# Convolution output slots in plain float32, interleaved with memory slots one by one

**Profile.** How to read it: one execution, slowest core, us unless ns; L and a number is a source line. 1 busy time by engine, 2 the same in 40 slices (tenths; PEclk the granted TensorE clock), 3 DMA queues, 4 the chain that set the end, 5 groups by cost and what they waited for, 6 DMA issues and landing times.

```text
span 1588.4 us, 34403 instructions
## 1 busy us (share of the span) xinstructions
PE 1481.2 (93%) x13994; PEld 1404.4 (88%) x13994; DVE 813.8 (51%) x1216; ACT 453.5 (29%) x718; POOL 522.6 (33%) x342
## 2 busy tenths in 40 slices
PE   5999999999888899989899988789999999999997
PEld 4999999989767899976799987369999999999997
DVE  5489999873897766345434423337322122211248
ACT  4322223343562223413222213222333122211221
POOL 3455453024011000002455530036444344543542
PEclk9999999999999999989999999999999999999999
DMA  4222227223343110226232334532122222222123
GB/s 151 76 71 75 79 68 111 72 81 114 119 137 88 18 15 15 64 73 229 90 132 78 121 119 171 199 128 79 56 77 80 76 70 79 66 80 79 66 80 106
DMA packets 78240, 146.44 MB, mean 92 GB/s; under 512 B 43777, under 2 KB 48513, under 8 KB 75713
## 3 DMA queue, kind: packets, MB, share of 16 engines
q1 hardware_dynamic: 70928, 128.08, 25.5%
q0 software_dynamic: 4496, 16.78, 3.1%
q10 hardware_dynamic: 2720, 0.20, 0.1%
HBM read 127.97 MB, written 15.09 MB: 90 GB/s over the span
## 4 chain that ended last, share of the span: by engine, by line
PE 29%; issue 21%; POOL 11%; DVE 4%; ACT 2%; SPq 1%; DMA 1%; POOLq 0%; DVEq 0%; ACTq 0%; PEldq 0%
PE ps L442 11%; PE ps L553 10%; POOL wlo L420 9%; PE ps L361 2%; POOL hdl L2116 2%; PE ps L2337 1%; DMA kc<-in_kc 1%; SPq L567 1%; PE ps L2257 1%; SPq L576 1%; PE ps L2281 0%; PE ps L2346 0%; ACT pex L1482 0%; DVE ht L1989 0%; PE ps L2394 0%
## 5 line engine op out<-in xcount | busy, mean ns | idle before, releaser
L420 POOL TENSOR_TENSOR wlo<-raw,whi 128x1024 fp32r<-128x1024 f32 x142 | 364.9, 2570 | 483.9 <-ACT whi L409 483.7
L409 ACT ACTIVATE whi<-raw 128x1024 fp32r<-128x1024 f32 x150 | 158.2, 1054 | 301.6 <-PE ps L442 275.6
L442 PE MATMUL ps<-fnl,whi 128*128 128x320 f32 x704 | 161.2, 310 | 0.0
L442 PE MATMUL ps<-fnh,wlo 128*128 128x320 f32 x704 | 161.0, 310 | 0.0
L442 PE MATMUL ps<-fnh,whi 128*128 128x320 f32 x704 | 161.0, 310 | 0.0
L442 PE MATMUL ps<-xnl,whi 128*128 128x320 f32 x672 | 155.5, 313 | 4.0 <-POOL wlo L420 4.0
L442 PE MATMUL ps<-xnh,whi 128*128 128x320 f32 x672 | 153.8, 310 | 0.0
L442 PE MATMUL ps<-xnh,wlo 128*128 128x320 f32 x672 | 153.8, 310 | 0.0
L442 PEld LDWEIGHTS ps<-xnl,whi 128*128 128x128 f32 x672 | 113.2, 189 | 6.2 <-POOL wlo L420 4.5
L442 PEld LDWEIGHTS ps<-fnl,whi 128*128 128x128 f32 x704 | 118.4, 189 | 0.2
L442 PEld LDWEIGHTS ps<-fnh,wlo 128*128 128x128 f32 x704 | 118.2, 188 | 0.0
(11 more groups left out here) (376 smaller groups left out, 3031.5 us busy)
## 6 DMA issues: line engine op xcount, KB each, us to landing
raw<-in_slots SPq DMA_DIRECT2D x158, 512.0 KB, 3.4
mem_w<-in_slots POOLq DMA_DIRECT2D x16, 512.0 KB, 4.1
kc<-in_kc SPq DMA_DIRECT2D x4, 2048.0 KB, 8.4
vc<-in_vc SPq DMA_DIRECT2D x8, 1024.0 KB, 8.9
xin<-in_x SPq DMA_DIRECT2D x4, 640.0 KB, 8.1
tmp_g<-tmp POOLq DMA_DIRECT2D x8, 320.0 KB, 2.5
tmp_m<-pr POOLq DMA_DIRECT2D x8, 320.0 KB, 3.0
m1t<-tmp_m SPq DMA_DIRECT2D x1, 2560.0 KB, 12.9
```

Source lines behind the costliest of these rows:

```text
L409: nc.scalar.activation(whi[s][:].rearrange("p a b -> p (a b)"), raw[s][:], ACT.Copy).then_inc(S["w_hi"], 1)
L420: on.tensor_tensor(wlo[s][:].rearrange("p a b -> p (a b)"), raw[s][:], whi[s][:].rearrange("p a b -> p (a b)").bitcast(F32), ALU.subtract) ...
L442: last = nc.tensor.matmul(cut(ps[s], h, n), a[:, k, :], b[:, k, h * w:(h + 1) * w], start=(k == 0 and q == 0), stop=(k == k_tiles - 1 and ...
```

**Old kernel.**

| | before |
|---|---|
| median of 3 runs | 1592.52 us |
| profiled execution, its span | 1590.12 us, 1588.4 us |
| TensorE busy in the span | 1481.2 us, 93% |
| VectorE busy in the span | 813.8 us, 51% |
| last gate product starts | 396.26 us |
| first, last VectorE product of the preparation start | 401.09 us, 478.50 us |
| conv slot, 24 fp32r matmuls, when undisturbed | 399.41 to 403.2 us |
| memory slot, 16 matmul records, when undisturbed | 3.45 us |

**Reference program.**

```python
c = silu(layernorm(depthwise_conv(u)))
conv_out = c @ p["w_o_conv"]                      # 512 -> 1024
r, k, v, wd, ad, gd = split(shifted projection)
w_log = -softplus(-(w0 + tanh(wd) @ w_up)) - 0.5  # decay, per tile of 128 channels
a = sigmoid(a0 + ad @ a_up); kk = normalized(k * k_k)
merged = gates[:, :D] * conv_out + gates[:, D:] * rwkv_out
mk, mv = rms(mem) @ w_k_mem, rms(mem) @ w_v_mem   # 256 memory rows
h = h + swiglu(rms(h))                            # the norm ahead of it is touched too
```

**Patch.** The conv slots are multiplied once in plain float32 from the loaded weights (`mem_w[0]`, `mem_w[1]`) and the unsplit conv output `cv`; the copies and subtractions for them are gone. One conv slot stands in each tile (slot 0 ahead of tile 0), and memory slots 0 to 3 stand in tiles 1, 3, 5 and 7. The memory tile is fetched after the first conv result is stored, and scaled in tiles 0 and 1. GpSimd clears and casts the spread table after the last gate and not ahead of the last two weight splits. The two conv sums stand at other places in the gate slots, the loads of `lw` and `smask` eight slots earlier, and the norm ahead of the feed-forward part three steps later.

```diff
-            dense(pe, "gate", xnh, xnl, part=(8, 2), inside=lambda s, k: conv_mean() if (s, k) == (0, 1) else None)
-            dense(pe, "gate", xnh, xnl, part=(10, 2), inside=lambda s, k: conv_variance() if (s, k) == (0, 4) else None)
+            dense(pe, "gate", xnh, xnl, part=(8, 2), inside=lambda s, k: conv_mean() if (s, k) == (1, 0) else None)
+            dense(pe, "gate", xnh, xnl, part=(10, 2), inside=lambda s, k: conv_variance() if (s, k) == (1, 0) else None)
...
                 for k in range(CT):
-                    if c == 0:
-                        pe.wait_ge(S["cl_ready"], k + 1)
-                    for q, (a, b) in enumerate(((whi[s], cl), (whi[s], ch), (wlo[s], ch))):
-                        for h in range(2):
-                            last = nc.tensor.matmul(cut(ps[2], h), a[:, k, :], b[:, k, h * HALF:(h + 1) * HALF],
-                                                    start=(k == 0 and q == 0), stop=(k == CT - 1 and q == 2))
+                    for h in range(2):
+                        last = nc.tensor.matmul(cut(ps[2], h), mem_w[s][:, P * k:P * k + P], cv[:, k, h * HALF:(h + 1) * HALF],
+                                                start=(k == 0), stop=(k == CT - 1))
...
             low_rank(0)
+            conv_slot(0)
             for j in range(DT):
...
                 last.then_inc(S["rnb_ready"], 1)
+                if j % 2:
+                    memory_slot(pe, j // 2, memory_bank(j // 2))
                 if j:
                     pe.wait_ge(S["prep_dve"], 9 * (j - 1) + 5)
                     head_sum(j - 1, p_rk, S["bonus_used"])
-                if j < 4:
-                    conv_slot(2 * j)
                 if j + 1 < DT:
                     low_rank(j + 1)
-                if j < 4:
-                    conv_slot(2 * j + 1)
-                else:
...
-                    memory_slot(pe, j - 4, memory_bank(j - 4))
+                    conv_slot(j + 1)
...
# SyncE
             sp.dma_start(smask[:], io["smask"]).then_inc(S["lw_in"], 16)
+            load_slots(sp, COUNT["gate"][0] - 8, COUNT["gate"][0])
             load_slots(sp, COUNT["gate"][0], COUNT["conv"][0])
...
+            sp.wait_ge(S["lw_in"], 32)
             sp.wait_ge(S["pr_zero"], 6)
             for r in (0, 32):
                 sp.dma_start(spread_f[r:r + 16, :], io["erow"]).then_inc(S["lw_in"], 16)
-            load_slots(sp, COUNT["conv"][0], COUNT["orwkv"][0])
+            n0 = COUNT["conv"][0]
+            for c in range(DT):
+                sp.wait_ge(S["mm_done"], n0 + c + 1 if c >= 2 else n0 + 1)
+                sp.dma_start(mem_w[c % 2][:, 0:DC], io["slots"][n0 + c][:, 0:DC]).then_inc(raw_in[c % 2], 16)
...
# ScalarE
-                if j < 3:
-                    conv_high(act, c0 + 2 * j + 2)
-                if j == 4:
-                    scaled_memory(range(4, DT))
-                if j > 4:
-                    memory_evict(act, j - 5, memory_bank(j - 5))
+                if j < 2:
+                    scaled_memory(range(4 * j, 4 * j + 4))
                 if j + 1 < DT:
                     low_rank(j + 1)
                     rate_factor(j + 1)
-                if j < 3:
-                    conv_high(act, c0 + 2 * j + 3)
-                if j == 3:
-                    scaled_memory(range(4))
+                if j in (2, 4, 6):
+                    memory_evict(act, j // 2 - 1, memory_bank(j // 2 - 1))
...
# VectorE
-                if 1 <= j <= 4:
-                    gated_conv(2 * j - 1)
-                    if j < 4:
-                        conv_low_weight(dve, n0 + 2 * j + 1)
+                if j:
+                    gated_conv(j)
...
-                if j < 4:
-                    gated_conv(2 * j)
+                if j == 0:
+                    gated_conv(0)
...
-                if j < 3:
-                    conv_low_weight(dve, n0 + 2 * j + 2)
...
# GpSimd
+            for j in range(8):
+                s = j % 2
+                if j < 7:
+                    lo_part(pool, 0, n0 + 9 + j)
+                await_(pool, psum_free[s], (n0 + j) // 2 + 6)
+                pool.dma_start(io["g2"][j:j + 1, :, :].rearrange("a p n -> (a p) n"), tmp[s][:, 0:NT]).then_inc(g2_out[s], 16)
+            await_(pool, S["cs_ready"], CT)
+            nc.gpsimd.memset(spread_f[:], 0.0).then_inc(S["pr_zero"], 1)
+            await_(pool, S["lw_in"], 64)
+            nc.gpsimd.tensor_copy(spread[:], spread_f[:]).then_inc(S["pr_zero"], 1)
             n0 = COUNT["conv"][0]
             for c in range(DT):
                 s = c % 2
-                if c == 6:
-                    pool.wait_ge(S["w_lo"], n0 + DT)
+                if c == 1:
+                    pool.wait_ge(S["w_lo"], n0)
                     pool.dma_start(memg[:], io["mem"]).then_inc(S["mem_moved"], 16)
+                    memory_load(pool, 0)
+                    memory_load(pool, 1)
                 await_(pool, psum_free[s], (n0 + c) // 2 + 2)
                 pool.dma_start(io["m1"][c:c + 1, :, :].rearrange("a p n -> (a p) n"), pr[s][:, 0:NT]).then_inc(m1_out[s], 16)
...
-                          inside=lambda s, k: norm_pe(pe, 3, n3_bufs) if (s, k) == (0, 4) else None)
+                          inside=lambda s, k: norm_pe(pe, 3, n3_bufs) if (s, k) == (0, 7) else None)
```

More of the change, by code:

```diff
@@ L132, in program @@
         xnf = [at(f"xnf{s}", V_O + 10240 + s * 2560, [P, NT]) for s in range(2)]
-        ch = at("ch", W_O + T20, [P, CT, NT], F32R)
-        cl = at("cl", B_O + T20 // 2, [P, CT, NT], F32R)
+        cv = at("cv", W_O + T20, [P, CT, NT])
         spread_f = at("spread_f", W_O + T20 + 4 * CT * NT, [48, D])
@@ L321, in program @@
             lora_tanh conv_step late_step conv_done mean_ready centred square_ready square_summed var_ready dev_ready inv_ready
-            cn_ready cs_ready ch_ready cl_ready stored lw_in
+            cn_ready cs_ready ct_ready stored lw_in
             rn_ready z_ready tz_ready kf_ready rnb_ready e_ready prep_dve bonus_in
@@ L345, in memory_store, with memory_buffer @@
             pool.dma_start(io[("mk", "mv")[m // DT]][:, m % DT, :], mem_out[:]).then_inc(S["mem_moved"], 16)
+        def memory_buffer(m):
+            return 2 + m % 2 if m < 4 else m % 4
         def memory_load(pool, m):
-            if m >= 4:
-                await_(pool, S["mem_done"], m - 3)
-            pool.dma_start(mem_w[m % 4][:], io["slots"][SLOTS["mk"][0] + m]).then_inc(mem_w_in[m % 4], 16)
+            n0, b = COUNT["conv"][0], memory_buffer(m)
+            if m < 2:
+                await_(pool, S["mm_done"], n0 + 2)
+            elif m in (4, 5):
+                await_(pool, S["mm_done"], n0 + m + 5)
+            else:
+                await_(pool, S["mem_done"], m - 1 if m < 4 else m - 3)
+            pool.dma_start(mem_w[b][:], io["slots"][SLOTS["mk"][0] + m]).then_inc(mem_w_in[b], 16)
         def memory_slot(pe, m, out):
-            pe.wait_ge(mem_w_in[m % 4], 16 * (m // 4) + 16)
+            b = memory_buffer(m)
+            pe.wait_ge(mem_w_in[b], 16 * len([n for n in range(m + 1) if memory_buffer(n) == b]))
             if m >= 1:
-                pe.wait_ge(S["mem_evicted"], m - 1 if m not in (9,) else m)
+                pe.wait_ge(S["mem_evicted"], m if m < 4 or m == 9 else m - 1)
             for k in range(DT):
@@ L360, in memory_slot @@
                     pe.wait_ge(S["mem_scaled"], k + 1)
-                last = nc.tensor.matmul(out, mem_w[m % 4][:, P * k:P * k + P], memg[:, k, :], start=(k == 0), stop=(k == DT - 1))
+                last = nc.tensor.matmul(out, mem_w[b][:, P * k:P * k + P], memg[:, k, :], start=(k == 0), stop=(k == DT - 1))
             last.then_inc(S["mem_done"], 1)
@@ L371, in memory_bank @@
         def memory_bank(m):
-            if m < 8:
-                return ps[2 if m < 4 else 1][:, 512 * (m % 2):512 * (m % 2) + NMEM]
-            b = 1 if m == 8 else m % 2
+            if 4 <= m < 8:
+                return ps[1][:, 512 * (m % 2):512 * (m % 2) + NMEM]
+            b = 1 if m < 4 or m == 8 else m % 2
             return ps[3][:, 512 * b:512 * b + NMEM]
@@ L386, in load_slots @@
                         .then_inc(raw_in[s], 16)
[L388 to L401, removed]
         def hi_part(act, i, m, first=False):
@@ L1157, in _ @@
                     .then_inc(S["history_in"], 16)
-            load_slots(sp, 4, COUNT["gate"][0])
+            load_slots(sp, 4, COUNT["gate"][0] - 8)
             sp.wait_ge(S["u_ready"], CT + 1)
@@ L1332, in _ @@
                 act.wait_ge(S["cn_ready"], 2 * j + 2)
-                nc.scalar.activation(up[:, j, 0:NT], acc[:, j, :], ACT.Tanh).then_inc(S["ch_ready"], 1)
+                nc.scalar.activation(up[:, j, 0:NT], acc[:, j, :], ACT.Tanh).then_inc(S["ct_ready"], 1)
             rwkv_gate(4)
             gate_high(6)
-            for j in range(CT):
-                act.wait_ge(S["cs_ready"], j + 1)
-                nc.scalar.activation(ch[:, j, :], acc[:, j, :], ACT.Copy).then_inc(S["ch_ready"], 1)
             rwkv_gate(5)
```

(64 more changed lines are left out.)

**Outcome.** Run time stayed within half a per cent, up by 0.49%.

The changed kernel takes 1596.59 us (median of 10 runs, 1594.77 to 1598.53), beside 1589.78 us for the kernel before in the same comparison (10 runs, 1582.88 to 1593.45). The ratio is 1.0049, with a 95% interval of 1.0033 to 1.0066: slower by half a per cent, where 1588.5 us had been forecast.

A forecast was written before the change was run, and what follows sets the result against it. TensorE was taken to bound the gates and VectorE the preparation's eight tiles before the change, TensorE the pairs from tile 2 after it. Terms -9 +7 +1 -3 gave about 4 us faster: 1588.5 us, range 1581 to 1596.

The forecast's parts named there:

- The gates' term (-9): Gates: moving the conv sums and the spread table removes TensorE waits and slow matmuls behind them; 9 us gained.
- The other part of the term: Gates: TensorE no longer loses 2.17 us to a GpSimd weight split behind the spread table, plus about 1.6 us slow matmuls.
- The norm's term (-3): Later norm: TensorE's 2.1 us wait for its squares and the slow matmuls after it go; 3 us gained.
- The head's term (+7): Preparation's start: table and first conv weights come after the last gate; first p_kk at 13 us, not 5.9; 7 us lost.
- The tiles' term (+1): First p_kk to last product: late memory tile slows tiles 0 and 1, later pairs take 17 us; stays near 77 us.
- The case for the other side: Preparation: shared queues, late start and two TensorE waits slow tiles 0 and 1; 8 us more, 1597 us; slower: 0.15.

**Why the prediction was wrong.**

The forecast was 1588.5 us, about 4 us faster, from a sum of four terms: -9 in the gates, +7 at the head of the preparation (from the first low-rank product, at the end of the gates, to the first p_kk, the VectorE product that reads the spread norms), +1 in its eight tiles, -3 at the later norm. Measured was 1596.59 us, a ratio of 1.0049 (1.0033 to 1.0066) to the kernel before, and 6.8 us more by the medians. In the profiles the four terms came to -5.1, +7.5, +4.4 and +0.3. So three steps failed: twice a wait that was moved was counted as gone (gates and norm), and the loss in the tiles was put too low.

**Main cause of the slowdown, shown.** Two things that the preparation needs at its start are asked for too late. (1) GpSimd clears and casts the spread table after the last gate, and SyncE loads the first conv weights behind the table in the same queue; the first p_kk moved from 5.85 to 13.34 us after the last gate. (2) GpSimd asks for the memory tile after the first conv store, and ScalarE, which scales it ahead of the second tile's tanh, waited 17.89 us for it; tile 0 grew from 10.56 to 17.47 us. With both put earlier, and everything else as in the change, the kernel took 1583.60 us: 13.0 us less than the changed kernel, and a ratio of 0.9951 (0.9933 to 0.9969) to the kernel before.

The table and the conv weights alone gave 5.1 us in the stretch from the gates' second half to the end of the preparation, the memory tile alone 7.25, both 14.1. That both gave 1.7 us more than the two added up is no more than such stretches differ between single profiles: the head took 13.34 us in the changed kernel, 14.90 with the memory tile alone fetched earlier, and 14.51 in a run that changed neither.

**The gates' term (-9) failed first: 5.1 us came.** The prediction counted the old wait for the conv sum (3.6 us, with 1.6 more for the slow matmuls behind it) as gone once the sum was put later. It was traded. The later mean let VectorE centre later and ScalarE square later (from 339.20 us; 336.66 before). ScalarE, in order, made the tanh of the ninth gate and the high part of a coming weight only after those squares; GpSimd then made that weight's low part from 345.45 to 347.80, and TensorE waited 2.57 us for it, with the granted clock at 0.83 of full speed, between the levels of 1.2 and 2.4 GHz, in the 9.8 us that follow:

```profile
339.20 2.88 ACT L1319 ACTIVATE up<-acc 128x640 f32<-128x640 f32 x4 [6.63 <-DVE acc L1665]
...
343.39 0.71 ACT L1308 ACTIVATE tmp<-ps 128x640 f32<-128x640 f32 x1
343.99 1.05 ACT L403 ACTIVATE whi<-raw 128x1024 fp32r<-128x1024 f32 x1
...
347.86 0.61 PE L436 MATMUL ps<-xnl,whi 128*128 128x320 f32 x2 [2.57 <-POOL wlo L414]
```

With the two sums put back at their old places the wait of 3.55 us came back, that of 2.57 us went, and this half of the gates was only 0.95 us longer. The other part of the term held: against the kernel before, the kernel with the sums put back was 4.1 us shorter there (64.66 against 68.78), where 3.8 us had been counted for the table's leaving the gates. The table need not have left them, though: back among the gates, but cleared ahead of the last weight split and cast behind it, it left this half at 63.66 us, as in the changed kernel.

**The norm's term (-3) failed the same way, by the trace; no run changed it alone.** TensorE no longer waits 2.1 us for the squares; it waits 2.4 us for a weight split a little later, for ScalarE makes that weight's high part (at 1125.89 us) only behind a tanh that needs the finished norm. From the first matmul of the dense part ahead of the norm (1048.25 us before, 1055.34 after) to VectorE's second feed-forward product (1138.89, 1146.31) the kernel before took 90.64 us and the changed one 90.97; the experiments, with the same code there, took 89.45 to 92.52. The waits of TensorE show the new one (window 1048 to 1140 us of the changed kernel):

```profile
PE ps L436 <- POOL wlo L414: 2.4, 1, 2.4
```

**The head's term (+7) was right.** 13 us from the last gate to the first p_kk were forecast, 13.34 measured, and the mechanism was the one named. TensorE waited 4.40 us for the conv weights and then ran the first conv slot in 6.21 us and not 4.57; the granted clock of the head was 0.87. The table itself was cast by 399.72 us, before TensorE came to it at 405.64: it cost time by holding up the weights behind its load. With the table and the weights early the head took 7.24 us; the 1.4 us left above the 5.85 of before go with the conv slot that now stands ahead of tile 0.

**The tiles' term (+1) was too small: it was +4.4** (81.2 us from the first p_kk to the end of the last product, 76.8 before). The mechanism was the one forecast, a late memory tile that holds up ScalarE; the sum was off. 6 us lost in tile 0, several in tile 1 and 17 us for each later pair were to make 77 us. Counted from the old lengths of the two tiles (10.56 and 12.57) these terms make over 80; they make 77 only if each of the two is counted from half a pair, as 14.5 and some 11.5 us.

- Tile 0 took 17.47 us, one chain: 5.7 us from its p_kk until GpSimd, behind the first conv result, asked for the memory tile, 6.5 until it landed, 1.6 for the scaling, and 3.6 through the next tile's tanh and scan. TensorE's clock did not set this length, for TensorE itself waited 2.66 us for that tanh.
- Tile 1 took 13.13 us. Its memory slot stood still for 3.09 us until ScalarE had scaled the other four tiles; with the memory tile fetched earlier this wait was gone, and tile 1 took 10.33.
- A later pair took 17.65 us and not 17, with 4.57 us for a float32 conv slot and 3.72 for a memory slot where 4.3 and 3.5 had been put. Tiles 2 to 7 were still 3.1 us faster than before, as forecast (50.63 us; three pairs of 17 make 51).

**The case for the other side** was given 15% and named 1597 us: that the late start and two long TensorE waits leave it slow through tiles 0 and 1, for 8 us more in the preparation. The waits and the slow clock came, but the preparation cost only 3.9 us more than the sum had, and the gates and the norm some 7. That it names the measured time is luck in part: it counted from 1592.52 us, and the kernel before took 1589.78 in the comparison. That the memory tile and the weights share the queues mattered little: the tile landed in 6.5 us, 5.9 before.

The page "PSUM — Partial Sum Buffer" of the Trainium skill, section "Engine vs sequencer instructions", says that the queues of ScalarE, VectorE and GpSimd are strict FIFO. This trace agrees: the tanh of tile 1, whose product was long done (its matmuls ended by 408.52), began at 420.10, directly behind the scaling that had waited for the memory tile.

**What to carry to other kernels.**

When work that only fills gaps (here the memory projection) is moved forward, move its loads forward first, and look at what stands behind its wait in every in-order engine; fetching the memory tile earlier made tile 0 shorter by 6.0 us (17.47 to 11.52). A load that waits for another engine's result holds up the loads behind it in its queue: here the conv weights behind the table, for 4.40 us of waiting on TensorE. A wait of TensorE taken out of a pipeline is worth its length only if the engines that fed it have slack: taking out one of 3.6 us gave 1 us here. Follow the producer's next duties one slot further before counting the gain.

**What was not expected of the hardware.**

A cast on VectorE of 160 elements per partition took 5.54 us in the changed kernel and 0.24 us before. It lasted from 345.27 to 350.81 us; GpSimd ran two weight splits in that time, ending at 347.80 and 350.70, and the cast ended right behind the second.

```profile
345.27 5.54 DVE L1671 CAST rnh<-rnq 128x160 fp32r<-128x160 f32 x1
```

```profile
345.45 2.35 POOL L414 TENSOR_TENSOR wlo<-raw,whi 128x1024 fp32r<-128x1024 f32 x1
...
348.32 2.38 POOL L414 TENSOR_TENSOR wlo<-raw,whi 128x1024 fp32r<-128x1024 f32 x1
```

The three experiments that kept the moved sums show the same (5.53 to 5.55 us). With the sums put back the cast started at 344.28, ahead of the split at 345.86, and took 0.24 us.

The page "SBUF — State Buffer" of the Trainium skill, section "SBUF: two separate sides", says that a VectorE operation in a two-port mode, or with two SBUF inputs, shares a port pair with GpSimd under an exclusive lock and that the loser blocks fully. These rows agree that VectorE stood still through GpSimd's work; in which mode the cast ran they do not show, and the cast was off the critical path. How it lost they do not show either: its record starts 0.18 us ahead of the first split's, and it waited for both.

The loss behind a TensorE wait can be as long as the wait, and it differs between kernels for the same wait. The second conv slot stands behind 2.47 us of waiting in the changed kernel and in all four experiments; it took 7.27 us in the changed kernel (granted clock 0.62 from 411.0 to 418.3 us), 7.02 with the table and the memory tile early, and 6.07 to 6.24 in the other three, against 4.57 undisturbed. The kernel before has the same wait of 2.47 us, so the late starts are not its cause.
